# A three-mixer decoder trunk on one core: the start, the end and the latent-attention scores rearranged

## What was changed

- Scores of C: `q_r` becomes two tiles of 128 rows, one for even and one for odd heads, with zeros in the 64 rows of the other head (written once per layer by VectorE), so that all four matmuls take 128 rows. ScalarE copies the rotated parts with three instructions instead of one in every even head.
- Start: the attention norm's rows have a semaphore and a transpose of their own, the other two norms follow later. The first two chunks of `x` are split by halves (two tiles of 128 columns each). TensorE does 8 products of zeros before and 5 after the first chunk's transposes. ScalarE has a small copy ahead of its first work, and issues the load of the rotation table later. The transposes of later chunks stand at other units.
- End: the last unit does all matmuls of token tile 0 before those of tile 1; each tile has its own addition and store.

```diff
--- before.py
+++ after.py
@@ -195,7 +195,7 @@
-        qk_n, qk_r = part(0, 512), part(512, 512)
+        qk_n, k_r, q_r = part(0, 512), part(512, SEQ), (part(768, SEQ), part(1536, SEQ))
         iq_t, bq_t, ik_t = part(1024, SEQ), part(1280, SEQ), part(1536, SEQ)
@@ -215,10 +215,12 @@
         act_emptied, dve_emptied = sem("act_emptied"), sem("dve_emptied")
-        const_landed, gains_landed = sem("const_landed"), sem("gains_landed")
+        attn_landed, const_landed, gains_landed = sem("attn_landed"), sem("const_landed"), sem("gains_landed")
         stored = [sem(f"stored{j}") for j in range(NC)]
         rope_landed = sem("rope_landed")
+        half_t, half_hi, half_lo, gcol_out = sem("half_t"), sem("half_hi"), sem("half_lo"), sem("gcol_out")
+        zeros_ready, top_rows, top_added = sem("zeros_ready"), sem("top_rows"), sem("top_added")
         pool_const, gcol_t, gains_free = sem("pool_const"), sem("gcol_t"), sem("gains_free")
@@ -335,11 +337,14 @@
             out_rows = out.rearrange("a (t p) n -> p (a t) n", p=P)
-            for j in range(NC):
+            for j in range(NC - 1):
                 sp.wait_ge(x_ready[j], 16 * (DEPTH + 1))
                 sp.dma_start(out_rows[:, :, j * N:(j + 1) * N], xs[:, :, j * N:(j + 1) * N]).then_inc(stored[j], 16)
+            for t in range(NT):
+                sp.wait_ge(top_added if t == 0 else x_ready[NC - 1], 1 if t == 0 else 16 * (DEPTH + 1))
+                sp.dma_start(out_rows[:, t, (NC - 1) * N:], xs[:, t, (NC - 1) * N:]).then_inc(stored[NC - 1], 16)
             for j in range(NC):
-                sp.wait_ge(stored[j], 16)
+                sp.wait_ge(stored[j], 16 * (NT if j == NC - 1 else 1))
@@ -375,6 +380,21 @@
+            def last_unit(n, m, op, kt, pair, width=N):
+                s = m % RING
+                pe.wait_ge(hi_ready, n + (m + 1))
+                pe.wait_ge(lo_ready, lo_count(n, m))
+                for t in range(NT):
+                    for k in range(KU):
+                        for j in range(2):
+                            pe.matmul(bank(pair, t, width), op[j][:, kt + k, t * P:(t + 1) * P], w_hi[:, s, k, 0:width],
+                                      start=False, stop=False)
+                    for k in range(KU):
+                        mm = pe.matmul(bank(pair, t, width), op[0][:, kt + k, t * P:(t + 1) * P], w_lo[:, s, k, 0:width],
+                                       start=False, stop=(k == KU - 1))
+                    mm.then_inc(unit_done if t else top_rows, 1)
             def whole(n, m0, op, pair, after, width=N, need=None):
@@ -413,10 +433,30 @@
+            def turn_over(count):
+                for _ in range(count):
+                    pe.matmul(acc[:, 6, 0:P], p_t[:, 0, 0:P], p_t[:, 0, P:2 * P], start=True, stop=True)
+            pe.sem_inc(unit_done, RING)
+            pe.wait_ge(zeros_ready, 1)
+            turn_over(8)
             pe.wait_ge(pool_const, 5)
-            pe.wait_ge(const_landed, 16 * 3)
-            pe.transpose(acc[:, 7, 0:72], small[0:72, 0:P], ident[0:72, 0:72]).then_inc(gcol_t, 1)
-            pe.sem_inc(unit_done, RING)
+            pe.wait_ge(attn_landed, 16)
+            pe.transpose(acc[:, 7, 0:DEPTH * KT], small[0:DEPTH * KT, 0:P],
+                         ident[0:DEPTH * KT, 0:DEPTH * KT]).then_inc(gcol_t, 1)
+            def other_norms():
+                pe.wait_ge(const_landed, 16 * 2)
+                pe.wait_ge(gnow_ready, 1)
+                pe.transpose(acc[:, 7, 0:72], small[0:72, 0:P], ident[0:72, 0:72]).then_inc(gcol_t, 1)
+            def first_half(half):
+                for k in (0, 1) if half == 0 else (2, 3):
+                    for t in range(NT):
+                        at = k * SEQ + t * P
+                        mm = pe.transpose(acc[:, 4 + at // 512, at % 512:at % 512 + P], xs[:, t, k * P:(k + 1) * P], ident[:, :])
+                mm.then_inc(half_t if half == 0 else x_t, 1)
@@ -426,15 +466,29 @@
                 def need_x(m):
-                    if m % 2 == 0:
+                    if l == 0 and m == 0:
+                        pe.wait_ge(half_lo, 1)
+                    elif l == 0 and m == 2:
+                        pe.wait_ge(half_lo, 2)
+                    elif l == 0 and m in (1, 3):
+                        pe.wait_ge(x_lo, m // 2 + 1)
+                    elif m % 2 == 0:
                         pe.wait_ge(x_lo, l * (2 * NC) + (m // 2 + 1))
+                def second_x():
+                    first_x_cols(0, 1)
+                    other_norms()
+                def last_x():
+                    pe.wait_ge(gcol_out, 1)
+                    first_x_cols(0, 3)
                 if l == 0:
-                    first_x_cols(0, 0)
-                    first_x_cols(0, 1)
-                    pe.wait_ge(gnow_ready, 1)
-                rest = {0: lambda: first_x_cols(0, 2), 2: lambda: first_x_cols(0, 3)} if l == 0 else \
-                    {1: lambda: first_x_cols(l, 3)}
+                    pe.wait_ge(x_ready[0], 16)
+                    first_half(0)
+                    first_half(1)
+                    turn_over(5)
+                rest = {0: second_x, 1: lambda: first_x_cols(0, 2), 3: last_x} if l == 0 else {1: lambda: first_x_cols(l, 3)}
                 for e in range(2):
@@ -560,9 +614,7 @@
                             pe.wait_ge(C["qk_sb"], h + (e + 1))
-                            r = slice(C_ROPE * e, C_ROPE * (e + 1))
-                            scores(acc[:, 6, 0:KEYS], [qk_n[:, 0:SEQ], qk_r[r, 0:SEQ]],
-                                   [qk_n[:, SEQ:2 * SEQ], qk_r[r, SEQ:2 * SEQ]], C["scored"])
+                            scores(acc[:, 6, 0:KEYS], [qk_n[:, 0:SEQ], q_r[e]], [qk_n[:, SEQ:2 * SEQ], k_r], C["scored"])
@@ -689,6 +741,9 @@
                         for u in range(2):
+                            if l == DEPTH - 1 and last and (c, u) == (NC - 1, 1):
+                                last_unit(n, m0 + 2 * c + u, opa, JIT + 4 * (kk % 2) + KU * u, c)
+                                break
                             unit(n, m0 + 2 * c + u, opa, JIT + 4 * (kk % 2) + KU * u, c, first and u == 0, last and u == 1)
@@ -754,13 +809,13 @@
                 rows = g.rearrange("l (k p) -> (l k) p", p=P)
-                act.dma_start(small[row:row + rows.shape[0], 0:P], rows).then_inc(const_landed, 16)
+                act.dma_start(small[row:row + rows.shape[0], 0:P], rows).then_inc(const_landed if row else attn_landed, 16)
                 row += rows.shape[0]
-            act.dma_start(rope_sb[:, :, :], rope_tab.rearrange("(t p) n -> p t n", p=P)).then_inc(rope_landed, 16)
             act.sem_inc(act_emptied, 2)
             act.sem_inc(h_sb, 1)
+            copy(root_sb[:, 47:48], ident[:, 0:1])
@@ -769,16 +824,33 @@
-                hi(n, nq, 0)
                 act.wait_ge(gnow_ready, l + 1)
-                first_x_hi(0)
-                hi(n, nq, 1)
-                first_x_hi(1)
+                if l == 0:
+                    src = acc[:, 4:6, :].rearrange("p b (k s) -> p (b k) s", s=SEQ)
+                    act.wait_ge(half_t, 1)
+                    copy(opa[0][:, 0], src[:, 0], gnow[:, 0:1])
+                    copy(opa[0][:, 1], src[:, 1], gnow[:, 1:2]).then_inc(half_hi, 1)
+                    hi(n, nq, 0)
+                    act.wait_ge(x_t, 1)
+                    copy(opa[0][:, 2], src[:, 2], gnow[:, 2:3])
+                    copy(opa[0][:, 3], src[:, 3], gnow[:, 3:4]).then_inc(x_hi, 1)
+                    hi(n, nq, 1)
+                    src = acc[:, 2:4, :].rearrange("p b (k s) -> p (b k) s", s=SEQ)
+                    act.wait_ge(x_t, 2)
+                    copy(opa[0][:, 4], src[:, 0], gnow[:, 4:5])
+                    copy(opa[0][:, 5], src[:, 1], gnow[:, 5:6]).then_inc(half_hi, 1)
+                    copy(opa[0][:, 6], src[:, 2], gnow[:, 6:7])
+                    copy(opa[0][:, 7], src[:, 3], gnow[:, 7:8]).then_inc(x_hi, 1)
+                    act.dma_start(rope_sb[:, :, :], rope_tab.rearrange("(t p) n -> p t n", p=P)).then_inc(rope_landed, 16)
+                else:
+                    hi(n, nq, 0)
+                    first_x_hi(0)
+                    hi(n, nq, 1)
+                    first_x_hi(1)
                 hi(n, nq, 2)
                     hi(n, nq, 3)
-                    first_x_hi(3)
                 else:
@@ -790,7 +862,7 @@
-                through(n, nq, 0, {1: lambda n: first_x_hi(3)} if l else {})
+                through(n, nq, 0, {1 if l else 0: lambda n: first_x_hi(3)})
                 through(n, nq, UB, {0: lambda n: root(l * ROOTS + 1, stats[:, 0:2], root_sb[:, 0:2]),
@@ -894,7 +966,10 @@
                             if e == 0:
-                                copy(qk_r, acc[:, 5, :])
+                                for m in range(2):
+                                    r = slice(C_ROPE * m, C_ROPE * (m + 1))
+                                    copy(q_r[m][r, :], acc[r, 5, 0:SEQ])
+                                copy(k_r, acc[:, 5, SEQ:2 * SEQ])
```

(53 more changed lines are left out.)

## The program it belongs to

```python
for l in range(DEPTH):
    h = _rmsnorm(x, attn_norm[l])
    x = x + _hybrid_mixer(h, ..., w_in[l], ..., w_out[l])
    h = _rmsnorm(x, ffn_norm[l])
    gate, up = jnp.split(h @ w_gate_up[l], 2, axis=-1)
    x = x + (jax.nn.silu(gate) * up) @ w_down[l]
return x

# in the mixer, for C (C_QK_DIM = 128 + 64):
cq = _rope(_rmsnorm(c_q.reshape(bsz, seq, C_HEADS, C_QK_DIM), c_q_norm), C_ROPE_DIM)
kv = (_rmsnorm(c_kv, c_kv_norm) @ w_kv_b).reshape(bsz, seq, C_HEADS, C_NOPE_DIM + C_V_DIM)
k_rope = jnp.broadcast_to(c_kr[:, :, None, :], (bsz, seq, C_HEADS, C_ROPE_DIM))
ck = _rope(_rmsnorm(jnp.concatenate([k_rope, k_nope], axis=-1), c_k_norm), C_ROPE_DIM)
c_o = _dense_attention(cq, ck, c_v, C_QK_DIM ** -0.5)
```

## Where the time went without the edit

| | |
|---|---|
| median of 3 runs | 2933.19 us (2933.13 to 2934.45) |
| the profiled execution | 2933.26 us, its span 2931.5 us |
| PE busy | 2916.9 us (100% of the span), 13209 instructions |
| DVE busy | 1756.9 us (60%) |
| ACT busy | 1497.1 us (51%) |
| the chain that ended last | PE 98%, DVE 1% |
| DMA | 567.33 MB, mean 194 GB/s |

### Profiler output for the unedited kernel

One profiled execution on the slowest core, in us unless ns is written; L12 is line 12 of the kernel. 1 busy time (PEld: TensorE's weight loads), 2 busy tenths in 40 slices (PEclk: granted clock), 3 DMA queues, 4 the chain that ended last, 5 costly groups with the idle time before them and its releaser, 6 DMA issues.

```text
span 2931.5 us, 35380 instructions
## 1 busy us (share of the span) xinstructions
PE 2916.9 (100%) x13209; PEld 2406.3 (82%) x13209; DVE 1756.9 (60%) x2140; ACT 1497.1 (51%) x1959; POOL 1.5 (0%) x9
## 2 busy tenths in 40 slices
PE   8999999999999999999999999999999999999999
PEld 7888888888888888888888888888888888888887
DVE  6577855576655555544575878555766555555454
ACT  4455554554556556544444455545545555556443
POOL 0000000000000000000000000000000000000000
PEclk9999999999999999999999999999999999999999
DMA  7666656675666666666666666656656666666655
GB/s 229 189 186 187 195 174 177 210 241 189 187 195 193 192 193 192 193 194 193 192 195 175 193 188 193 181 178 222 226 185 192 194 193 193 188 198 192 194 193 168
DMA packets 291271, 567.33 MB, mean 194 GB/s; under 512 B 18968, under 2 KB 24928, under 8 KB 291168
## 3 DMA queue, kind: packets, MB, share of 16 engines
q1 hardware_dynamic: 283872, 540.54, 61.0%
q10 hardware_dynamic: 7296, 25.44, 2.5%
HBM read 551.23 MB, written 14.68 MB: 193 GB/s over the span
## 4 chain that ended last, share of the span: by engine, by line
PE 98%; DVE 1%; ACT 0%; issue 0%; DMA 0%; ACTq 0%; DVEq 0%; PEld 0%; PEldq 0%
PE acc L369 63%; PE acc L374 31%; PE acc L401 1%; PE acc L392 1%; PE acc L399 1%; PE acc L407 0%; PE acc L412 0%; PE acc L413 0%; DVE w_lo L1094 0%; ACT w_hi L711 0%; DVE nat L1094 0%; DMA small<-in_c_kv_norm_dram 0%; DVE small L1094 0%; DVE arena L1094 0%; DVE tmp L1094 0%
## 5 line engine op out<-in xcount | busy, mean ns | idle before, releaser
L1094 DVE TENSOR_TENSOR w_lo<-w_raw,w_hi 128x1024 fp32r<-128x1024 f32 x1024 | 1252.1, 1224 | 1118.6 <-ACT w_hi L711 1112.9
L711 ACT ACTIVATE w_hi<-w_raw 128x1024 fp32r<-128x1024 f32 x1024 | 1085.0, 1060 | 1380.1 <-PE acc L374 1346.0
L369 PE MATMUL acc<-w_hi,opa_hi 128*128 128x512 f32 (+1 forms) x2368 | 935.5, 395 | 2.0 <-DVE opa_lo L1165 2.0
L369 PE MATMUL acc<-w_hi,opa_lo 128*128 128x512 f32 (+1 forms) x2368 | 920.2, 389 | 0.0
L369 PE MATMUL acc<-w_hi,opb_hi 128*128 128x512 f32 x1728 | 673.4, 390 | 0.0
L369 PE MATMUL acc<-w_hi,opb_lo 128*128 128x512 f32 x1728 | 672.3, 389 | 0.0
L374 PE MATMUL acc<-w_lo,opa_hi 128*128 128x512 f32 (+1 forms) x2368 | 631.2, 388 | 0.0
L369 PEld LDWEIGHTS acc<-w_hi,opa_hi 128*128 128x128 f32 x2368 | 444.7, 188 | 99.4 <-issue 13.4
L374 PEld LDWEIGHTS acc<-w_lo,opa_hi 128*128 128x128 f32 x2368 | 444.5, 188 | 91.0
L369 PEld LDWEIGHTS acc<-w_hi,opa_lo 128*128 128x128 f32 x2368 | 445.2, 188 | 86.0
L374 PE MATMUL acc<-w_lo,opb_hi 128*128 128x512 f32 x1728 | 461.9, 389 | 0.0
(11 more groups left out here) (146 smaller groups left out, 936.5 us busy)
## 6 DMA issues: line engine op xcount, KB each, us to landing
w_raw<-in_w_gate_up_dram SPq DMA_DIRECT2D x352, 512.0 KB, 4.4
w_raw<-in_w_in_dram SPq DMA_DIRECT2D x336, 512.0 KB, 3.6
w_raw<-in_w_down_dram SPq DMA_DIRECT2D x176, 512.0 KB, 4.5
w_raw<-in_w_branch_dram SPq DMA_DIRECT2D x64, 512.0 KB, 4.5
w_raw<-in_w_out_dram SPq DMA_DIRECT2D x64, 512.0 KB, 3.9
gate_store<-nat ACTq DMA_DIRECT2D x24, 512.0 KB, 4.0
arena<-gate_store ACTq DMA_DIRECT2D x24, 512.0 KB, 5.8
w_raw<-in_w_kv_b_dram SPq DMA_DIRECT2D x16, 512.0 KB, 3.7
```

What stands on the lines that cost most here:

```text
L369: pe.matmul(bank(pair, t, width), op[j][:, kt + k, t * P:(t + 1) * P], w_hi[:, s, k, 0:width], start=(first and k == 0 and j == 0), stop=F ...
L711: return act.activation(out, in_, ACT.Copy, scale=scale)
L1094: return dve.tensor_tensor(out, a, b, op)
```

## On the chip

The edit saved 0.54% of the run time.

The kernel after takes 2917.66 us (median of 5 runs, 2917.47 to 2918.08), the kernel before in the same comparison 2934.22 us (2933.13 to 2934.45): ratio 0.9946, 95% interval 0.9936 to 0.9957. The profiled execution took 2917.48 us. Predicted were 2914.7 us, in a range from 2909 to 2923: faster, as forecast, by 16.6 us instead of 18.5.

The account below looks back on a forecast made before the run. The prediction took TensorE to bound the kernel, at 98% of the chain that ended last. Its terms, 13.5, about 3, about 1 and about 1 us, summed to 18.5 us off 2933.2: 2914.7 us, range 2909 to 2923.

Parts of the forecast that it names:

- The score's term: Scores of the C heads: 128 rows throughout should save about 0.85 us in each of 16 scores, 13.5 us.
- The start's term: Start of the kernel: about 3 us from starting the first unit sooner, about 1 us more from keeping TensorE busy.
- the earlier first unit: At the start, the attention norm issued first and half a chunk being enough should save about 3 us.
- a TensorE kept busy by zeros: At the start, zeros should shorten the first unit and the transposes behind it, 5.2 us before, by about 1 us.
- the last addition and store: At the end, half the last addition of 1.22 us and a little of its store should fall away: about 1 us.
- The added copies and memsets: Extra work of ScalarE and VectorE, which are about half idle, should stay hidden behind TensorE.

## Review

### Why the prediction was right, and where its terms were off

**The main cause: C's scores no longer change between 64-row and 128-row matmuls.** TensorE bounds the kernel (98% of the chain that ended last, before and after), so time saved in its own order of work comes out at the end. The prediction put the largest term there, and that was right. A score of a C head took 2.20 us from its first weight load to that of the next unit (256 weight rows by 512 columns, the piece in which the large products run), and takes 1.32 with zero rows beside the 64 rotated ones; there are 16. With this part of the change alone, the kernel took 2921.25 us against 2933.35, 12.1 us less; the whole change took it to 2917.66, 15.7 us less than the same 2933.35. Wider matmuls are cheaper here because the cost lies in the change of the row count: with the 64-row matmuls kept, but ordered 128, 64, 64, 128 instead of 128, 64, 128, 64, the score took 1.71 us and the kernel 2927.4 us. Four changes (three inside the score, one to the next unit) cost 0.88 us (2.20 - 1.32): the weight load sat idle for about 0.12 us at the two behind matmuls of 128 columns and for 0.33 us at the two behind 256 columns, and not at all between two 64-row matmuls. The Trainium skill, page "TensorEngine Tiling (Array Packing)", section "Key Properties", says that changing the tiling mode, unlike changing the tile, drains TensorE; the trace agrees, in that the wait is longer behind the longer matmul (0.33 against 0.12 us).

**The score's term was 1.3 us too large.** The prediction took the time up to the next unit's first load for the whole and gave each score 0.85 us, 13.5 in all. That time did shrink, by 0.88. But behind the old score the next unit's second load came 0.10 us after its first (2012.63, 2012.73), behind the new one 0.21 us (1997.71, 1997.92). Of the 0.88 us, 0.11 were given back there; that matmuls still running hold these loads up is likely, but not shown. What counts is by how much more the kernel after is ahead of the kernel before behind each score: 0.76 to 0.77 us, 12.2 in all.

**The start's term was 1.4 us too large: the gain came and was given back.** The prediction gave 3 us to the earlier first unit and 1 us to a TensorE kept busy by zeros. The first unit came even 4.5 us earlier (8.18 instead of 12.70), and with the transposes behind it it took 3.7 us instead of 5.2, so that the second came 6.0 us earlier; but by the eighth unit 2.6 us were left. About 1.0 of the 3.4 us that were lost is only order: the kernel after does the transposes of the third chunk of `x` (512 columns) behind the second unit and not the first. The rest was lost for the most part to VectorE, which works in order: the remainder of the second unit's weights stood behind work on the second chunk of `x`, and that of the seventh behind a sum of squares. TensorE's matmuls waited 1.02 and 0.64 us for them, and the two units took 1.3 and 0.9 us longer than in a run without these waits. In that run, the kernel after with the two put in another order, the eighth unit came 1.74 us earlier and the kernel took 2915.67 us instead of 2917.66. The step that failed was to count the first unit's start and not the order of the engine that feeds the units behind it: the prediction put that loss at nothing. That the start's term missed by only 1.4 us is in part luck, since both of its gains were larger than forecast (4.5 and 1.5 us instead of 3 and 1).

**The products of zeros do pay, within that start.** The kernel after gives TensorE 13 small products of zeros around the first chunk's transposes. Without them it took 2920.17 us instead of 2917.66, and its profiled span was 2.1 us longer: the first unit's matmuls started 0.43 us apart instead of 0.23. The kernel before ran at a granted clock of 0.50, the lower of the two levels (1.2 of 2.4 GHz), from 14.2 to 17.4 us, after 1.00 in the first 1.4 us of its first unit; TensorE had had no work up to 6.80 us and had waited 2.05 us for that unit, which began at 12.70. The Trainium skill, page "TensorE: Matmul & The Clock Gate", section "What's actually happening", says that the clock is at half speed when TensorE was idle; the pace of the first unit with and without zeros agrees (0.23 and 0.43 us from matmul to matmul). Of the 2.6 us at the start, 2.1 hang on the zeros in this sense: without them the first unit comes nearly as early, but is slow, and uses up most of what was gained. Which of the two groups of zeros, 8 before the transposes or 5 behind, is needed was not tested.

**The end was sized right.** The prediction gave about 1 us to the last addition and store, now made for each token tile by itself. From the last unit's first load to the end of the span it was 7.7 us and is 6.8. The last addition takes 0.69 us instead of 1.22 and the last store has half the bytes. This part was read from the two traces only; no run had the end alone.

**The added copies and memsets stayed hidden**, as predicted: from one C score to the next the kernel after loses no more than 0.01 us of what it is ahead.

### What to carry to other kernels

Where short contractions stand between full ones on TensorE, price the change of the row count (here 0.12 to 0.33 us each) before the matmuls: filling up with zero rows removed all four of a score here, and putting matmuls of one row count side by side removed two. When a first unit is made to start earlier, follow the in-order engines that feed the second to the eighth; what stays of the gain is read some units later, not at the first.

### What the hardware showed unexpectedly

- Four 64-row matmuls of A's or the indexer's scores, two in each half of the rows, last 0.86 us up to the next unit's first load, the wait of 0.33 us behind them included; two 128-row matmuls of B's last 0.66. These 16 scores stand between units of 128 rows and keep their two changes of the row count in the kernel after: its weight load is idle for 5.4 us in all before them, none of which the profile explains, and for 0.33 us behind each. What could be had there was not tried.
- The granted clock as the profile's column gives it read 1.00 in a stretch at the start where every load took 0.33 us instead of 0.19. The pace of the loads shows the clock there, the column doesn't.
- The 13 executions of the kernel before spread over 2.9 us (2931.71 to 2934.65), the 5 of the kernel after over 0.6. In the four traces without the zeros the first unit with the transposes behind it took 5.2 to 6.2 us, in the two with them 3.7. That the clock at the start makes the spread fits this, but was not shown.
- With the same products of zeros ahead of them, the first chunk's eight transposes took 1.09 us in the trace of the kernel after and 1.82 in that of the kernel with VectorE's order changed. So the moment at which the pace rises was not the same in the two.
